# First layer's recurrence: differences of exponents made by VectorE instead of GpSimd, two levels ahead

### What is the reference?

```python
def step(state, blk):                      # one chunk of 64 tokens
    qb, kb, vb, gb = blk                   # gb: log of the forget gate
    cum = jnp.cumsum(gb, axis=2)
    rel = cum[:, :, :, None, :] - cum[:, :, None, :, :]
    decay = jnp.where(causal, jnp.exp(jnp.minimum(rel, 0.0)), 0.0)
    scores = jnp.einsum('bhtk,bhsk,bhtsk->bhts', qb, kb, decay)
    out = (jnp.einsum('bhts,bhsv->bhtv', scores, vb)
           + jnp.einsum('bhtk,bhkv->bhtv', qb * jnp.exp(cum), state))
    ...
```

### Which lines change?

The block of GpSimd in `hgrn` is taken out. The same two subtractions for each of the twelve steps go to VectorE's stream, as a function `diff(s)` with the same operands, buffers and waits. The differences of steps 0 and 1 stand between `decays(0)` and `merge(0)`, that of step 2 behind `level(0)`, and that of step s+2 right behind `level(s)`, ahead of `merge(s)`.

```diff
-                @block.gpsimd
-                def _(pool):
-                    for s in range(2 * LV):
-                        d, b = s // LV, LEVELS[s % LV]
-                        pool.wait_ge(hg["cum"], 2 * p + d + 1)
-                        if s >= 2:
-                            pool.wait_ge(hg["exp"], 12 * p + s - 1)
-                        m = b // 2 - 1 + d
-                        v = CUM[d].rearrange("p (n b) -> p n b", b=b)
-                        o = DD[s % 2].rearrange("p (n b) -> p n b", b=b)
-                        ref = v[:, :, m:m + 1].broadcast_to([P, T // b, b // 2])
-                        pool.tensor_tensor(o[:, :, 0:b // 2], ref, v[:, :, 0:b // 2], ALU.subtract)
-                        pool.tensor_tensor(o[:, :, b // 2:], v[:, :, b // 2:], ref, ALU.subtract).then_inc(hg["diff"], 1)
...
+                    def diff(s):
+                        d, b = s // LV, LEVELS[s % LV]
+                        dve.wait_ge(hg["cum"], 2 * p + d + 1)
+                        if s >= 2:
+                            dve.wait_ge(hg["exp"], 12 * p + s - 1)
+                        m = b // 2 - 1 + d
+                        v = CUM[d].rearrange("p (n b) -> p n b", b=b)
+                        o = DD[s % 2].rearrange("p (n b) -> p n b", b=b)
+                        ref = v[:, :, m:m + 1].broadcast_to([P, T // b, b // 2])
+                        dve.tensor_tensor(o[:, :, 0:b // 2], ref, v[:, :, 0:b // 2], ALU.subtract)
+                        dve.tensor_tensor(o[:, :, b // 2:], v[:, :, b // 2:], ref, ALU.subtract).then_inc(hg["diff"], 1)
...
                     decays(0)
+                    diff(0)
+                    diff(1)
                     merge(0)
                     factors(0)
                     decays(1)
                     level(0)
+                    diff(2)
                     for s in range(1, 2 * LV):
                         level(s)
+                        if s + 2 < 2 * LV:
+                            diff(s + 2)
                         merge(s)
```

### What does the profiler show before the change?

The page is one execution under the profiler, slowest core; times in us unless marked ns, Lnnn a source line. Parts: engine busy times, 40 slices in busy tenths (PEclk is TensorE's granted clock), DMA queues, the critical chain, the costliest instruction groups (busy, mean ns, idle before and its releaser), DMA issues. The chain is left out here.

```text
span 2220.9 us, 31280 instructions
## 1 busy us (share of the span) xinstructions
PE 1908.9 (86%) x10969; PEld 1032.4 (46%) x10970; DVE 847.0 (38%) x1995; ACT 455.3 (21%) x837; POOL 405.8 (18%) x427
## 2 busy tenths in 40 slices
PE   3997879787979999998999976986799989989994
PEld 1444434444444555555555533543555555555551
DVE  2027262727662232233233327556623223332233
ACT  1014232424001111111111101662111111111110
POOL 0003030303111222222122212110112222222221
PEclk7998989898989999999999988998899999999997
DMA  9105181614347999999999946122589999999974
GB/s 322 45 38 180 63 312 51 198 60 169 129 159 286 359 387 382 370 385 373 361 382 385 349 181 249 50 76 90 227 303 392 399 391 392 377 381 373 394 274 171
DMA packets 155100, 581.05 MB, mean 262 GB/s; under 512 B 29617, under 2 KB 56497, under 8 KB 113409
## 3 DMA queue, kind: packets, MB, share of 16 engines
q1 hardware_dynamic: 128064, 517.64, 61.7%
q0 software_dynamic: 25216, 40.17, 5.3%
q10 hardware_dynamic: 1728, 22.02, 2.4%
HBM read 580.47 MB, written 51.07 MB: 284 GB/s over the span
## 5 line engine op out<-in xcount | busy, mean ns | idle before, releaser
L1273 POOL DMA_INDIRECT A<-token_rows,half x128 | 135.3, 1057 | 909.8 <-DVE half L1266 899.7
L1300 PE MATMUL PS<-W,A 128*64 128x256 f32 x2176 | 266.5, 400 | 27.7 <-DMA W<-in_exp_w_down 16.8
L1321 DVE SCALAR_TENSOR_TENSOR A<-A,PS 64x256 f32<-64x256 f32 (+1 forms) x128 | 61.6, 482 | 570.0 <-ACT A L1517 570.0
L1317 PE MATMUL PS<-W,A 128*64 128x512 f32 (+1 forms) x768 | 233.1, 597 | 0.0
L1302 PE MATMUL PS<-W,A 128*128 128x512 f32 x448 | 204.2, 610 | 21.8 <-DMA W<-in_exp_w_down 11.3
L1300 PEld LDWEIGHTS PS<-W,A 128*64 128x64 f32 x2176 | 177.7, 143 | 97.3 <-issue 28.8
L1517 ACT ACTIVATE A<-PS 64x256 f32<-64x256 f32 (+1 forms) x128 | 48.6, 380 | 693.2 <-PE PS L1300 401.4
L1288 PEld LDWEIGHTS PS<-ident,A 64*128 64x128 f32 (+1 forms) x1024 | 124.0, 198 | 97.6 <-issue 97.1
L1572 DVE COPY A<-PS 64x512 f32<-64x512 f32 (+1 forms) x128 | 88.6, 693 | 164.9 <-PE PS L1317 164.9
L1302 PEld LDWEIGHTS PS<-W,A 128*128 128x128 f32 x448 | 84.6, 194 | 122.6 <-issue 114.6
L1288 PE MATMUL PS<-ident,A 64*128 64x64 f32 (+1 forms) x1024 | 140.7, 278 | 0.0
(11 more groups left out here) (303 smaller groups left out, 2397.0 us busy)
## 6 DMA issues: line engine op xcount, KB each, us to landing
W<-in_exp_w_gate SPq DMA_DIRECT2D x96, 1024.0 KB, 10.0
W<-in_exp_w_up SPq DMA_DIRECT2D x96, 1024.0 KB, 14.2
W<-in_exp_w_down SPq DMA_DIRECT2D x96, 1024.0 KB, 17.6
W<-in_ada_w SPq DMA_DIRECT2D x24, 2048.0 KB, 7.9
HT<-in_exp_w_gate SPq DMA_DIRECT2D x32, 1024.0 KB, 9.8
HT<-in_exp_w_up SPq DMA_DIRECT2D x32, 1024.0 KB, 14.4
A<-in_exp_w_down SPq DMA_DIRECT2D x32, 1024.0 KB, 16.3
W<-in_ev_w_in SPq DMA_DIRECT2D x24, 512.0 KB, 7.7
```

The costliest lines, as they stand in the source:

```text
L1273: return pool.indirect_dma_start(XG[o][0:sl, :], None, hd, bass.IndirectOffsetOnAxis(ap=IX[q][0:sl], axis=0), bounds_check=n_tok - 1, oob_ ...
L1300: mm = pe.matmul(PS[g][64 * n:64 * n + 64, 0:HID], x, w[:, n, k, :], start=(k == 0), stop=(k == KD - 1))
L1317: mm = pe.matmul(y, HX[o][:, sl * m:sl * m + sl], wd[:, m, 512 * n:512 * n + 512], start=(m == 0), stop=(m == 1))
```

### How fast was the old version?

| | |
|---|---|
| time, median of 3 runs | 2219.52 us (2217.69 to 2221.82) |
| profiled execution: time, span | 2222.69 us, 2220.9 us |
| granted TensorE clock, mean | 0.938 |
| TensorE busy | 1908.9 us (86%) |
| VectorE busy | 847.0 us (38%), 1995 instructions |
| ScalarE busy | 455.3 us (21%) |
| GpSimd busy | 405.8 us (18%), 427 instructions |
| steps of the four recurrence blocks, VectorE busy of stretch | 28.46 of 34, 28.84 of 38, 28.91 of 32, 30.58 of 38 us |

### What happened to the run time?

The kernel needs nearly the same time, 0.27% more.

| | before | after |
|---|---|---|
| time, median of 7 runs each | 2221.79 us (2217.69 to 2224.34) | 2227.95 us (2225.41 to 2230.77) |
| ratio, 95% interval | | 1.0027 (1.0017 to 1.0036) |
| span of the profiled execution | 2220.9 us | 2223.7 us |
| VectorE busy | 847.0 us | 855.9 us |
| GpSimd busy | 405.8 us | 328.9 us |

A forecast was written before the change was run, and what follows sets the result against it. VectorE was taken to set the pace where the change acts; four blocks' net costs, 2.9 + 0.5 + 2.9 + 1.1 = 7.4 us slower, gave 2226.5 us, between 2220.5 and 2231; slower by over 0.2% had chance 0.62.

The forecast's parts named there:

- VectorE sets the pace in the steps: First to last merge, VectorE runs back to back; eight added subtraction pairs at 0.68 us cost 5.4 us a block.
- Relief from GpSimd's subtractions: In the steps, VectorE instructions no longer stretched beside GpSimd's subtractions give back 2.1 to 2.6 us a block.
- The first four differences are free: Steps 0 to 3 cost nothing: head pairs balanced by faster factors, steps 2 and 3 inside the first merge's wait.
- The second block's merges take most of the work in, 0.5 us left: Second block's tail waits 6.9 us for TensorE behind streamed rows, absorbing most of 2.9 us; 0.5 us left.
- The fourth block's wait takes part in: In the fourth block a wait of 2.30 us absorbs part of the added work; 1.1 us left.

### Why was the prediction right in direction and size, and where a step missed?

The kernel became 0.27% slower (ratio 1.0027, 1.0017 to 1.0036), 2221.8 to 2228.0 us; 2226.5 us was forecast, 7 us above the 2219.5 us known then, and 6.2 were measured. The main cause is VectorE's occupation: apart from the end of the second block it works almost without a gap from the first to the last merge of a recurrence block, and the change gives it 96 more subtractions, 32.2 us at a step of 0.335 us. Back come 17.4 us, nearly all because its instructions with two operands in SBUF are no longer stretched by GpSimd's subtractions (products 7.9, factors 6.7, a scan 1.6 us; a small copy with one operand gives the other 1.1), and 6.9 us of idle time that the new work fills; another 1.6 us come back behind the last merges. 32.2 - 17.4 - 6.9 - 1.6 = 6.3 us, and the time rose by 6. The terms are read from one execution of each kernel.

- **VectorE sets the pace in the steps: right.** With eight of the twelve subtraction pairs done twice the blocks grew by 5.4, 5.5, 5.3 and 4.9 us from first to last merge, 8 x 0.67 us, and the kernel by 21.9 us. With the differences behind the merges instead of ahead of them it took 2228.34 us, as after the change, so it is not that order.
- **Relief from GpSimd's subtractions: right in kind.** With GpSimd made to repeat its subtractions into a buffer that nobody reads, the kernel took 2256.44 us, 28.5 us more, and VectorE was busy 31.2 us longer with the same instructions; the factors went from 0.68 back to 1.07 and 1.14 us. Had VectorE's two-operand instructions not been stretched before, the change would have cost up to 16 us more than it did (an estimate, the sum of the three shares above). Of the eight pairs' 5.4 us in a block, 2.1 to 2.6 were forecast to come back; in the first and third block the time from first to last merge rose by 2.65 and 2.63 us, so 2.7 came back (0.4 of it in the first block a wait at a merge), and 2.9 was forecast for what is left. The Trainium skill, in SBUF — State Buffer, section Who interferes with whom, says that a VectorE instruction with two SBUF inputs contends with a GpSimd instruction that reads SBUF, and that one with at most one SBUF input, outside the two-port modes, does not. The traces agree for both kinds: products fell from a mean of 0.49 to 0.42 us, while the merges, whose data come from PSUM, took 0.74 and 0.73 us. The small copy does not fit so plainly: with one operand in SBUF it took 0.45 us beside GpSimd's subtraction and 0.17 us without it, and whether it runs in a two-port mode the traces do not show.
- **The first four differences are free: right, with part of the reason missing.** With only these on VectorE the kernel took 2222.02 us against 2221.43 before, and its blocks 0.5 us more in all. The forecast balanced the pairs of steps 0 and 1, 1.34 us, by the factors alone; these give back 0.85 us, and the rest is the first factor's wait for ScalarE (0.7 us) and the shorter scan (0.4 us), which it did not count. In the full change the first merge came 0.65 and 0.5 us earlier in the first and third block, which the sum did not have. This gain is not firm: two other kernels with the same instructions up to there had it at 18.2 and 18.1 us after the first block's start, where it came at 18.1 before the change and at 17.4 after.
- **The second block's merges take most of the work in, 0.5 us left: this step failed.** The block was 2.55 us longer at its last merge, as much as the first and third from their first to their last. The forecast counted 6.9 us of waits at the block's end, but 1.6 of them belong to the first merge, and the 5.3 left lie behind VectorE's second pass over the states, while seven of the eight pairs stand ahead of it. There the time rose from 15.9 to 18.5 us; from the states' end to the last merge it stayed, 9.5 us before and 9.4 after. That end does not start at a time of its own: in the program its row matmuls wait for VectorE's states, and with the eight pairs doubled TensorE stood 2.9 us waiting for them, so the waits move along. Only 1.5 us came back, behind the last merge, and that is no slack either: the wait for streamed rows shrank from 3.2 to 1.9 us while a wait of 1.3 us for the next weights appeared, and the matmuls behind the wait ran faster. With 5.4 us more of work the block grew by 5.0 us. That the block's net of 1.0 us was near the forecast 0.5 is luck: it came about by another way than the one given.
- **The fourth block's wait takes part in: right.** The wait of 2.30 us at a merge inside the steps fell to 0.35 us, and first to last merge rose by 1.26 us, where the first three blocks rose by 2.6; forecast 1.1 for the block, measured 0.8. What ended that wait before is not settled by the traces, and no run was made for it.
- **Block by block** 2.9 + 0.5 + 2.9 + 1.1 = 7.4 us were forecast, and 2.1 + 1.0 + 2.3 + 0.8 = 6.3 measured, each rounded; the misses have both signs and partly cancel. Nothing behind the blocks gave it back: the attention blocks take 53.57 us in both kernels.

### What carries over to other kernels?

Moving work from GpSimd to a VectorE that is the pace of its stage costs the whole step of every instruction moved, less what GpSimd's presence took from VectorE's instructions with two SBUF operands; both can be read before, from the same instruction with and without GpSimd beside it (0.83 against 0.41 us here). Where the work goes into a wait for something else it is free, as with the first four differences. But a wait for TensorE or for a transfer is slack only if what ends it does not start from the engine that gets slower: trace the release back, since here the slot, the transfer and the matmuls all moved along.

### What did the runs show of the hardware?

With both engines at work on two-operand instructions neither runs at its own pace: in the run with both, where each made the same 96 half subtractions, VectorE's busy time rose by 31.2 us, and a half subtraction on GpSimd took 0.61 us where it ran alone and up to 1.7 us beside VectorE.

A wait that became shorter gave back almost twice its own difference in time. Before the change TensorE stood idle for 3.2 us ahead of the last row matmuls of the second block, and these 16 took 3.0 us at a granted clock of 0.62 over the stretch, between the levels of 1.2 and 2.4 GHz; after the change it stood idle for 1.9 us and they took 1.9 us at 1.00, the upper level. Windows over these matmuls, first before, then after:

```profile
326.70:329.70 3.00, 2.93 (x16) 0.39 (x16) 0.00 (x0) 0.00 (x0) 0.00 (x0) 0.62 1.19 290
```

```profile
328.20:330.10 1.90, 1.89 (x18) 0.39 (x20) 0.00 (x0) 0.00 (x0) 0.00 (x0) 1.00 1.17 317
```

That is 1.1 us of the 1.5 us by which the end of that block became shorter. Two other kernels fit: after an idle time of 3.3 us (only the first four differences moved) the same matmuls took 2.8 us at 0.66, after one of 1.0 us (pairs doubled) 1.9 us at 1.00. In all four TensorE had worked without a gap at a granted clock of 1.00 before it fell idle.
